# A product-key expert layer: every expert of both tables evaluated with a dense gate matrix, instead of gathers of the chosen rows

## The edit

The tables are no longer one DRAM array of rows to gather, but slabs of 1 MB in the same stream as the weights: 64 slabs of u (`U_SLABS`) and 64 of v in each layer, each for two values of the second key. On chip a layer now goes as follows.

- All queries and scores come first, in 12 units (`UNITS`); ScalarE copies the scores to SBUF, and VectorE makes 16 choices, one for each head and tile (`choose`: the same searches as before, 4 MAX8, 2 MATCH_REPLACE8 and 4 FIND_INDEX8 of 128 values, the candidate sums of 256, 2 MAX8, 1 MATCH_REPLACE8 and 2 FIND_INDEX8 of 256 values, and a comparison of 512). GpSimd turns places into key numbers (`picks_of`).
- For a u slab TensorE makes 16 matmuls of 256 columns: 256 experts times all 256 tokens. ScalarE takes gelu of it.
- The gate matrix of a token is a 128x128 product over its 128 choices: a one-hot matrix of first keys (GpSimd) times a one-hot matrix of second keys scaled by the softmax weight (VectorE). Four tokens make a group, 64 groups a layer. The groups run beside u slabs 26 to 47, three after each slab. VectorE multiplies the product into the activations at hand, ScalarE copies the rest for later.
- For a v slab TensorE makes 8 matmuls of 512 columns into four banks that add up over all 64 slabs.
- The memory keys and values of both layers are projected before layer 0's mixing stage. Constants and zeroed pads that the gates overwrite are loaded and zeroed again for layer 1. The norm of the expert layer's input is now transposed through `tok` like the mixing stage's.

```diff
+U_SLABS = V_SLABS = KEYS // 2
+V_ORDER = (*range(V_SLABS // 2, V_SLABS), *range(V_SLABS // 2))
+V_TAIL = 3
+AHEAD, TILE0_END, TILE1_END = 26, 37, 48
+TOKENS = 4
+TILE_GROUPS = P // TOKENS
+GROUPS_AFTER = 3
...
+UNITS = [(h, (0,)) for h in range(4)] + [(h, (1,)) for h in range(4)] + [(h, (0, 1)) for h in range(4, PEER_HEADS)]
...
+        gates = arena[:, :].rearrange("p (c t) -> p c t", t=T)
+        hot_a = [hot_home[:, n * HALF:(n + 1) * HALF] for n in range(2)]
+        hot_b = [hot_home[:, (2 + n) * HALF:(3 + n) * HALF] for n in range(2)]
+        LATER = (TILE0_END - AHEAD) * T
+        acts_later = flat_q[:, 0:LATER].rearrange("p (c t) -> p c t", t=P)
+        acts_now = [flat_q[:, LATER + n * HALF:LATER + (n + 1) * HALF] for n in range(2)]
...
+                def act_slab(s):
+                    w = slab((l, "u", s))
+                    if s >= 2:
+                        pe.wait_ge(u_act.sem, u_act.at(l, s - 1))
+                    for c in range(2):
+                        for k in range(KC):
+                            last = mm(bank[U_BANK[s % 2]][:, c * T:c * T + T], w[:, c * KC + k, :], xn[:, k, :],
+                                      start=(k == 0), stop=(k == KC - 1))
+                    last.then_inc(slab_done, 1)
+                def transposed_choices(tt):
+                    pe.wait_ge(picked.sem, picked.at(l, PEER_HEADS * (tt + 1)))
+                    pe.wait_ge(soft_ready.sem, soft_ready.at(l, tt + 1))
+                    for i in range(3):
+                        last = tr(bank[tt][:, i * P:i * P + P], picks[:, tt, i, :], ident)
+                    last.then_inc(choices_t.sem, 1)
+                def gate_group(g):
+                    pe.wait_ge(hot_a_made.sem, hot_a_made.at(l, g + 1))
+                    pe.wait_ge(hot_b_made.sem, hot_b_made.at(l, g + 1))
+                    if g >= 4:
+                        pe.wait_ge(group_copied.sem, group_copied.at(l, g - 3))
+                    for i in range(TOKENS):
+                        last = mm(bank[GATE_BANK[g % 4]][:, i * P:i * P + P], hot_a[g % 2][:, i * P:i * P + P],
+                                  hot_b[g % 2][:, i * P:i * P + P], start=True, stop=True)
+                    last.then_inc(group_done.sem, 1)
+                for i in range(len(UNITS)):
...
+                for s in range(U_SLABS):
+                    if s == AHEAD - 2:
+                        transposed_choices(0)
+                    if s == AHEAD + 2:
+                        transposed_choices(1)
+                    act_slab(s)
+                    if AHEAD <= s < TILE1_END:
+                        tt = 0 if s < TILE0_END else 1
+                        first = GROUPS_AFTER * (s - (AHEAD, TILE0_END)[tt])
+                        for g in range(first, min(first + GROUPS_AFTER, TILE_GROUPS)):
+                            gate_group(tt * TILE_GROUPS + g)
+                def weigh(s, tt, half):
+                    w = ring[:, SLAB_NO[l, "v", s] % RING2].rearrange("p b n -> p (b n)")
+                    for c in range(2):
+                        first, end = s == V_ORDER[0] and c == 0, s == V_ORDER[-1] and c == 1
+                        last = mm(bank[OUT_BANK[tt][half]][:, :], gates[:, 2 * s + c, tt * P:tt * P + P],
+                                  w[:, c * D + half * HALF:c * D + half * HALF + HALF], start=first, stop=end)
                     return last
...
-                def weighed_row(n):
-                    h, tt, k = n // PER_HEAD, n // TOPK % TT, n % TOPK
-                    pe.wait_ge(diag_ready.sem, diag_ready.at(l, n + 1))
-                    if n >= APART:
-                        pe.wait_ge(v_half_loaded[n - APART], 16 * (l + 1))
-                    for half in range(2) if n < GATHERS - 1 else (1,):
-                        ends = GATHERS - 2 if tt == 1 and half == 0 else GATHERS - 1 - TOPK * (1 - tt)
-                        last = mm(bank[4 + 2 * tt + half][:, :], diag[:, n % DIAGS, :],
-                                  row_slot(l, n)[:, D + 512 * half:D + 512 * half + 512],
-                                  start=(h == 0 and k == 0), stop=(n == ends))
-                    last.then_inc(v_used.sem, 1)
...
+                        for half in range(2):
+                            last = weigh(s, tt, half)
+                    last.then_inc(slab_done, 1)
...
+                def slab_acts(s):
+                    act.wait_ge(slab_done, after_slab((l, "u", s)))
+                    src = bank[U_BANK[s % 2]][:, :].rearrange("p (c t) -> p c t", c=2)
+                    if s < AHEAD:
+                        fn(pair_of(s), src, ACT.Gelu).then_inc(u_act.sem, 1)
+                        return
+                    if s == AHEAD:
+                        act.wait_ge(chosen.sem, chosen.at(l, PAIRS))
+                    if s < TILE0_END:
+                        step.did(fn(pair_of(s, (1,)), src[:, :, P:T], ACT.Gelu))
+                        fn(later_part(s), src[:, :, 0:P], ACT.Gelu).then_inc(u_act.sem, 1)
+                        return
+                    if s == TILE0_END:
+                        act.wait_ge(weighed.sem, weighed.at(l, 1))
+                    if s >= TILE0_END + 2:
+                        act.wait_ge(weighed.sem, weighed.at(l, weighed_by(s - 2)))
+                    now = acts_now[s % 2].rearrange("p (c t) -> p c t", c=2)
+                    if s < TILE1_END:
+                        step.did(fn(later_part(s), src[:, :, P:T], ACT.Gelu))
+                        fn(now[:, :, 0:P], src[:, :, 0:P], ACT.Gelu).then_inc(u_act.sem, 1)
...
+                def copied_group(g):
+                    act.wait_ge(group_weighed.sem, group_weighed.at(l, g + 1))
+                    fn(group_part(g, ahead_of(g), KEYS), group_bank(g, ahead_of(g), KEYS), ACT.Copy).then_inc(group_copied.sem, 1)
...
+                def choose(h, tt):
+                    n = tt * PEER_HEADS + h
+                    halves = [qall[:, h, j, tt * P:tt * P + P] for j in range(2)]
+                    rest = [masked[:, 0:KEYS], masked[:, KEYS:2 * KEYS]]
+                    of_half, place = topi[:, :, :], besti[:, :]
+                    dve.wait_ge(sc_copied.sem, sc_copied.at(l, SCORES.index((h, tt)) + 1))
+                    if n >= 2:
+                        dve.wait_ge(picked.sem, picked.at(l, n - 1))
...
+                    shape = [P, 2, TOPK, TOPK]
+                    v.tensor_tensor(hot[:, n % 2], digit[:, :, :].unsqueeze(3).broadcast_to(shape),
+                                    iota[:, 0:TOPK].unsqueeze(1).unsqueeze(1).broadcast_to(shape), ALU.is_equal).then_inc(chosen.sem, 1)
...
-                def product(n):
-                    tt, k = n // TOPK % TT, n % TOPK
-                    dve.wait_ge(row_loaded[PLACE[l][n]], 16 * PLACE_USE[l][n])
-                    u = row_slot(l, n)[:, 0:D]
-                    v.tensor_tensor_reduce(u, u, tok[:, tt, :], 1.0, 0.0, ALU.mult, ALU.add,
-                                           dots[:, tt, k:k + 1]).then_inc(u_used.sem, 1)
...
+                def second_hots(g):
+                    tt = g // TILE_GROUPS
+                    if g % TILE_GROUPS == 0:
+                        dve.wait_ge(choices_copied.sem, choices_copied.at(l, tt + 1))
+                    if g >= 2:
+                        dve.wait_ge(group_done.sem, group_done.at(l, g - 1))
+                    for i in range(TOKENS):
+                        t = g % TILE_GROUPS * TOKENS + i
+                        last = v.tensor_scalar(hot_b[g % 2][:, i * P:i * P + P], iota, by_choice[:, tt, 1, t:t + 1],
+                                               by_choice[:, tt, 2, t:t + 1], ALU.is_equal, ALU.mult)
+                    last.then_inc(hot_b_made.sem, 1)
+                def weighed_group(g):
+                    end = ahead_of(g)
+                    dve.wait_ge(group_done.sem, group_done.at(l, g + 1))
+                    v.tensor_tensor(group_part(g, 0, end), group_part(g, 0, end), group_bank(g, 0, end),
+                                    ALU.mult).then_inc(group_weighed.sem, 1)
+                def weighed_later(first, end, tt):
+                    dve.wait_ge(u_act.sem, u_act.at(l, end))
+                    dve.wait_ge(group_copied.sem, group_copied.at(l, TILE_GROUPS * (tt + 1)))
+                    part = pairs_of(first, end, tt)
+                    v.tensor_tensor(part, part, acts_later, ALU.mult).then_inc(weighed.sem, 1)
+                def weighed_now(s, tiles):
+                    dve.wait_ge(u_act.sem, u_act.at(l, s + 1))
+                    part = pair_of(s, tiles)
+                    now = acts_now[s % 2].rearrange("p (c t) -> p c t", c=2)[:, :, tiles_at(tiles)]
+                    v.tensor_tensor(part, part, now, ALU.mult).then_inc(weighed.sem, 1)
...
+                for tt in range(TT):
+                    for h in range(PEER_HEADS):
+                        choose(h, tt)
+                        if (h, tt) == (SOFT0_IN, 1):
+                            softmax_ends(0)
```

(218 more changed lines are left out.)

1005 lines of the change are left out of this document (310 added, 695 removed).

## What the kernel has to compute

```python
DEPTH = 2; SEQ = 256; D_MODEL = 1024
PEER_HEADS = 8; PEER_N_KEYS = 128; PEER_N_EXPERTS = 128 * 128; PEER_TOPK = 16
...
def peer_ffn(xn, wq, subkeys, u_tab, v_tab):
    q = (xn @ wq).reshape(b, s, PEER_HEADS, 2, PEER_HALF)
    sc = jnp.einsum('bshjc,hjkc->bshjk', q, subkeys)
    top_s, top_i = lax.top_k(sc, PEER_TOPK)
    cand = (top_s[..., 0, :, None] + top_s[..., 1, None, :]).reshape(..., PEER_TOPK * PEER_TOPK)
    best, ci = lax.top_k(cand, PEER_TOPK)
    i1 = jnp.take_along_axis(top_i[..., 0, :], ci // PEER_TOPK, axis=-1)
    i2 = jnp.take_along_axis(top_i[..., 1, :], ci % PEER_TOPK, axis=-1)
    idx = i1 * PEER_N_KEYS + i2
    g = jax.nn.softmax(best, axis=-1)
    # per token t and chosen expert e (heads and choices flattened):
    # out[t] = sum_e g[t, e] * gelu(xn[t] . u_tab[idx[t, e]]) * v_tab[idx[t, e]]
...
def second_block(x, mem, ...):
    for l in range(DEPTH):
        ...
        x = x + cat @ w_out[l]
        x = x + peer_ffn(rmsnorm(x, norm_ffn[l]), peer_wq[l], peer_subkeys[l], peer_u[l], peer_v[l])
```

## The kernel as it stood

| What | Number |
|---|---|
| Median of 3 runs | 3065.2 us |
| Profiled execution, span | 3064.3 us |
| PE (TensorE matmuls) busy | 2883.7 us, 94% |
| DVE (VectorE) busy | 2014.2 us, 66% |
| ACT (ScalarE) busy | 996.3 us, 33% |
| POOL (GpSimd) busy | 987.9 us, 32% |
| Queue q0 (the gathers) | 536.90 MB, 42.2% of 16 engines' span |
| Queue q1 (slabs) | 282.74 MB, 26.0% |
| HBM read | 828.10 MB |

### One profiled run, no edit

The page is one execution under the profiler, slowest core; times in us unless marked ns, Lnnn a source line. Parts: engine busy times, 40 slices in busy tenths (PEclk is TensorE's granted clock), DMA queues, the critical chain, the costliest instruction groups (busy, mean ns, idle before and its releaser), DMA issues.

```text
span 3064.3 us, 39414 instructions
## 1 busy us (share of the span) xinstructions
PE 2883.7 (94%) x14668; PEld 1939.3 (63%) x14668; DVE 2014.2 (66%) x4446; ACT 996.3 (33%) x2628; POOL 987.9 (32%) x664
## 2 busy tenths in 40 slices
PE   8999999999999999999999988888989998888877
PEld 8957898995995899798685433333448553333322
DVE  7753664775874656476577866666656686666665
ACT  1112231110101324021264444444445454444443
POOL 0010340000001043000013566666641256666664
PEclk9999999999999999999999999999999999999999
DMA  6544333554454333455458999999995799999998
GB/s 236 179 172 137 118 101 135 179 179 165 167 187 163 131 111 111 140 204 221 149 213 330 421 421 421 421 421 421 421 377 203 293 421 421 421 421 421 421 421 360
DMA packets 119999, 831.72 MB, mean 271 GB/s; under 512 B 13440, under 2 KB 16000, under 8 KB 21376
## 3 DMA queue, kind: packets, MB, share of 16 engines
q0 software_dynamic: 74592, 536.90, 42.2%
q1 hardware_dynamic: 43632, 282.74, 26.0%
q10 hardware_dynamic: 1584, 9.56, 0.9%
HBM read 828.10 MB, written 1.05 MB: 271 GB/s over the span
## 4 chain that ended last, share of the span: by engine, by line
PE 67%; DMA 15%; ACT 6%; DVE 5%; POOL 4%; issue 3%; ACTq 0%; POOLq 0%; SPq 0%; DVEq 0%
PE bank L531 12%; PE bank L2823 12%; DMA arena<-table_uv,idx 10%; PE bank L591 8%; PE bank L430 6%; DMA ring<-table_uv,idx 5%; PE bank L518 5%; PE bank L760 4%; PE bank L2503 3%; PE bank L1024 3%; POOL arena L3642 3%; PE bank L2691 2%; PE bank L457 2%; ACT diag L3101 2%; POOL ring L3642 1%
## 5 line engine op out<-in xcount | busy, mean ns | idle before, releaser
L2823 PE MATMUL bank<-arena,diag 128*128 128x512 f32 x1316 | 639.7, 612 | 99.2 <-ACT diag L3101 91.3
L3642 POOL DMA_INDIRECT arena<-table_uv,idx x324 | 490.9, 1515 | 442.0 <-issue 155.2
L3532 DVE CUSTOM_DVE_ANT_0 arena<-arena 128x1024 f32<-128x1024 f32 x330 | 403.1, 1224 | 231.7 <-DMA arena<-table_uv,idx 228.8
L2823 PEld LDWEIGHTS bank<-arena,diag 128*128 128x128 f32 x1316 | 229.6, 190 | 418.2 <-ACT diag L3101 239.7
L2823 PE MATMUL bank<-ring,diag 128*128 128x512 f32 x728 | 359.9, 620 | 60.6 <-ACT diag L3101 58.1
L2034 POOL TENSOR_TENSOR x_tok<-arena,ktail 128x1024 f32<-128x1024 f32 (+1 forms) x10 | 22.0, 2202 | 1003.5 <-ACT arena L1053 1003.5
L3642 POOL DMA_INDIRECT ring<-table_uv,idx x182 | 280.7, 1543 | 168.4 <-PE bank L2823 88.4
L3081 ACT ACTIVATE dots<-dots 128x1 f32<-128x1 f32 x512 | 103.5, 202 | 640.0 <-DVE dots L3532 635.6
L3532 DVE CUSTOM_DVE_ANT_0 ring<-ring,arena 128x1024 f32<-128x1024 f32 x182 | 222.9, 1225 | 134.5 <-DMA ring<-table_uv,idx 131.8
L2823 PEld LDWEIGHTS bank<-ring,diag 128*128 128x128 f32 x728 | 129.3, 193 | 241.3 <-ACT diag L3101 143.1
L3101 ACT ACTIVATE diag<-cst,dots 128x128 f32<-128x128 f32 x504 | 202.4, 402 | 47.8 <-PE bank L2823 1.1
(11 more groups left out here) (747 smaller groups left out, 5013.6 us busy)
## 6 DMA issues: line engine op xcount, KB each, us to landing
ring<-stream SPq DMA_DIRECT2D x238, 1024.0 KB, 4.9
ktail<-ln_rows ACTq DMA_DIRECT2D x6, 1024.0 KB, 5.0
arena<-stream SPq DMA_DIRECT2D x6, 1024.0 KB, 9.8
arena<-table_uv,idx POOLq DMA_INDIRECT x336, 20.6
ring<-table_uv,idx POOLq DMA_INDIRECT x182
arena<-mem_rows SPq DMA_DIRECT2D x2, 1024.0 KB, 9.8
more<-stream SPq DMA_DIRECT2D x2, 1024.0 KB, 8.5
cst<-stream SPq DMA_DIRECT2D x2, 1024.0 KB, 7.7
```

The costliest lines, as they stand in the source:

```text
L2823: last = mm(bank[4 + 2 * tt + half][:, :], diag[:, n % DIAGS, :], row_slot(l, n)[:, D + 512 * half:D + 512 * half + 512], start=(h == 0 an ...
L3532: v.tensor_tensor_reduce(u, u, tok[:, tt, :], 1.0, 0.0, ALU.mult, ALU.add, dots[:, tt, k:k + 1]).then_inc(u_used.sem, 1)
L3642: g.indirect_dma_start(out=row_slot(l, n), out_offset=None, in_=peer_uv, in_offset=number).then_inc(row_loaded[PLACE[l][n]], 16)
```

## Forecast, written ahead of the run

TensorE was to bound the expert layers, with some waits: 557 us a layer, 100 less than before, 200 over both; 3065 - 200 + 15 = 2880 us. It predicted 2885 us, between 2810 and 3010.

## Measured

The edit cost 27.2% of the run time.

The kernel got slower: 3897.23 us, the median of 4 runs (3896.17 to 3897.61), against 3064.68 us before. The ratio is 1.2717, with a 95% interval of 1.2699 to 1.2735: 832.6 us more, where 180 less were forecast.

What follows compares the result with a forecast made beforehand.

Steps and rivals of the forecast that it cites:

- The gathers' bytes set the time of the expert layers before: Both expert layers: DMA the limit at 659 and 656 us; halved bytes need 320 us, so TensorE becomes the limit.
- TensorE needs 502 us a layer: Expert layer's matmuls, if nothing waits: u slabs 221 us, v 220, gate products 29, queries and scores about 32.
- The choices, 125 us in a row on VectorE: Before the gates: sixteen choices of about 7.8 us make slab 26's gates wait until about 148 us.
- each slab's third group waits for one-hots: Gate stretch: GpSimd's four comparisons take 1.4 us; a slab with three groups about 6 us, 22 of them 132 us.
- About 15 us come back: Outside the expert slabs: memory projections now exposed and a norm no gather covers give back about 15 us.
- The strongest way to the other side: Gate stretch: GpSimd's comparison costs 1.3 us instead of 0.35, 200 us more a layer, about 3280 us; slower overall 0.08.

## Afterwards

### Why the prediction was wrong

**The main cause.** The dense expert layer is bound by TensorE's float32 matmuls, and these cost twice what was predicted: the profile writes a float32 matmul down as two records (2048 u calls left 4096), and the prediction took a record for a call. A layer's 1024 u calls take 442 us (64 slabs of 6.91) and its 512 v calls 440 us, 882 us together, and a whole layer before the change took about 660 (686 with the whole output projection ahead of it, for 1091 now). With half of the u calls left out the kernel took 3457.66 us instead of 3897.23, with half of the v calls left out as well 3021.49, and with the v calls in bfloat16, nothing else changed, 3352.87.

Step by step:

- *The gathers' bytes set the time of the expert layers before (0.99 of the DMA engines, 411 GB/s), and after the change TensorE would.* Right. After it the DMA share is 0.38 in the layers and TensorE is busy for 1048 of 1087 us and 1018 of 1056.
- *TensorE needs 502 us a layer: u 221, v 220, gates 29, queries and scores 32.* This is the step that failed, by a factor of two in all four terms. A dense run of 32 records in 6.91 us was divided by 32 and multiplied with calls in the source. A slab's 16 calls are 32 records. Measured: u 442, v 440, gates 65 (the stretch of 247 us less 21 slabs of 6.91 us and 37 us of waits), queries and scores 64; 1011 us. That is 509 us a layer more than the sum, 1018 over both, and the forecast was missed by 1012. The page of before could have told it:

```profile
L2823 PE MATMUL bank<-arena,diag 128*128 128x512 f32 x1316 | 639.7, 612 | 99.2 <-ACT diag L3101 91.3
L2823 PE MATMUL bank<-ring,diag 128*128 128x512 f32 x728 | 359.9, 620 | 60.6 <-ACT diag L3101 58.1
```

These diagonal products are two calls a gather, but for the last of a layer, which has one, so 1022 calls in the two layers, and 1316 + 728 = 2044 records. The same check shows where TensorE stood before: 511 such calls of 512 columns a layer, and the v slabs need 512. So TensorE's work on v hardly changed, and all of u's, which VectorE had done beside the gathers at 1.22 us a gather, was added to it. Those 442 us are more than the whole growth of a layer, 405 us.

- *The choices, 125 us in a row on VectorE, hold back the gates by some 26 us a layer (148 us, less 32 of queries and 90 of the first 26 u slabs).* The size of a choice was right: with half of the u products left out, the sixteen followed each other every 7.95 us, where 7.8 was said. The wait is wrong, which mostly follows from the step above: at its real price TensorE reached the gates 251 us after the first query, and the last choice was at its final comparison 75 us ahead of that. Even with the u slabs at twice the pace TensorE was busy for all of the 91 us of slabs ahead of the gates, and then waited 0.9 us. The choices were hidden.
- *In the gate stretch each slab's third group waits for one-hots, which makes a slab about 6 us.* The wait is there, and small: 36.6 us a layer, 73.2 us over both. A slab takes up to 11.65 us, of which 6.91 are its own 16 calls. GpSimd's part was undersized: four comparisons of 128 took 2.55 us and not 1.4. With three of the four left out the kernel got 38.4 us faster, 1% of its time; the rest of the wait stayed, for VectorE's one-hots.
- *About 15 us come back in memory projections and an uncovered norm.* Near: what runs ahead of the first layer's output projection takes 14.7 us more, with two more projections of 6.91 us in it, and the mixing between the layers 5.2 us more, with 3.9 us in which TensorE waits for the norm. That is 20 us.
- *The strongest way to the other side: GpSimd's comparison at 1.3 us.* It measured 0.62 us, and the kernel got slower in another way. The forecast of a slower kernel lacked the one rival that mattered, a wrong price of its largest term.

With another 502 us of TensorE a layer and the rest left as it was, the forecast would have read 2880 + 2 x 502 = 3884 us, 13 from the measured one. Part of that nearness is luck: 26 us a layer in it are a stall that didn't exist, and GpSimd's share was too small.

How a float32 matmul comes to cost this: 439.48 us for 512 calls of 512 columns are 858 ns a call, or 4.0 cycles of 2.4 GHz a column. The Trainium skill, in "FP8 and Floating Point Precision", section "TensorE Precision Notes", says that true float32 takes 4 passes through the array. The trace agrees, and adds that it shows them as two records of 429 ns.

### What to carry to other kernels

Before pricing a matmul from a profile, match a group's count with the calls of its line in the source; if there are two records a call, as for the float32 products here, the price of a call is two of them. A change from gathering chosen rows to computing all of them trades bytes for TensorE columns, so price those columns in the operands' type first: here half the bytes were bought with 442 us of u products a layer in a stage that had 659 us in all. When an engine is busy for the whole of a stretch, halving its work and seeing the time fall by that much is the quickest proof; the waits beside it, here 73 us of 3897, can come later.

### What the runs showed of the hardware

- A float32 product left two records a call, each with its own weight load, at 2.0 cycles of 2.4 GHz a column each. A float32 transpose of 128x128 left one: the 8 transposes of a tile of tokens are 8 records in the kernel after.
- A 512-column call in bfloat16, both operands read with a step of two elements out of float32 words, took about a quarter of the float32 one: 3.61 us for 16 calls in a row, 0.226 each, against 0.858. One weight load took 97 ns instead of 190.
- GpSimd compared 128 elements with a scalar of each partition in 624 ns, more than the quarter of the 1270 ns that its product of 512 elements took. VectorE made the same comparison and a multiplication in 364 ns. GpSimd's time per element rises as its operations get small: its products and sums of 512, 256, 128 and 64 elements took 1270, 722, 452 and 403 ns, so a small one can't be scaled down from a large one.
